# A two-block transformer step: the recurrence's triangular inverse in fp32, its gram products for both heads at once, and small moves between stages

## The chip, the cores and the metric

The kernel runs on one core of a Trainium2 chip. The metric is the device time of one launch in microseconds (us), as the median of several runs. TensorE is called PE in the rows, VectorE DVE, ScalarE ACT, GpSimd POOL and SyncE, which issues nearly all DMAs, SP. PEld is the load of matmul weights.

## What is computed

A first block (attention, convolution, routed experts) is followed by a second one with two branches, a recurrence with 16 heads of 64 and a sparse attention, and a gated feed-forward. All inputs and outputs are fp32, with 512 tokens of 1,024 features. What the change rewrites most is the recurrence:

```python
w_log = -jax.nn.softplus(-(w0 + jnp.tanh(wd) @ w2)) - 0.5
decay = jnp.exp(-jnp.exp(w_log.astype(f32)))
a = jax.nn.sigmoid(a0 + ad @ a2)
g = jax.nn.sigmoid(gd) @ g2
kk = kk / jnp.maximum(jnp.sqrt(jnp.sum(kk * kk, axis=-1, keepdims=True)), 1e-12)
k = k * (1.0 + (a - 1.0) * k_a)
y = wkv7_scan(r_h, heads(decay), k_h, v_h, -kk, kk * a_h)
y = ((y - mean) * lax.rsqrt(var + GN_EPS)).reshape(B, S, RWKV_DIM)
y = y * ln_w.astype(f32) + ln_b.astype(f32)
bonus = jnp.sum(r_h * k_h * r_k.astype(f32), axis=-1, keepdims=True) * v_h
y = y + bonus.reshape(B, S, RWKV_DIM)
return (y * g.astype(f32)).astype(z.dtype)
```

## The kernel before

Every engine has its instructions in the order in which the code writes them, with semaphores between engines; nothing is scheduled by a program. The stages follow each other in blocks with a barrier between them.

**The recurrence** (`rwkv_heads`) works on eight pairs of heads, and for each on four chunks (`NCH`) of 128 tokens. The scan in a chunk is solved in closed form. Gram products of decayed keys and receptances are made for each head and masked (`gram`, numbers 0, 1 and 2, one bank `SMALL` of PSUM for both heads in turn). One more product (`low_gram`) gives the strictly triangular matrix whose unit inverse is needed. `first_inverse` inverts blocks of two, and then six levels `s` double the block: `lx` multiplies the masked triangle by the inverse so far (the middle products, into bank `BETWEEN`, number 0), the result is evicted (`between`), `xlx` multiplies by the inverse once more from either side and adds into the banks that hold the inverse and its transpose (the growing products), and the changed parts are evicted (`grown`). There are 4 chunks × 2 heads of middle products in a level, of 128 weights by 64 columns, and twice as many growing products, in the last level as many. Everything in the inverse is held as a bf16 high part and a bf16 low part. So each product is three bf16 matmuls (`passes`: high×high, high×low, low×high), and each eviction two instructions, a cast on ScalarE and then a subtraction of it on VectorE.

Beside the inverse of pair `i` runs the `chain` of pair `i − 1`: for each chunk the right-hand side (`rhs`), `u` = inverse times it, the new state and the output `y`, in all twelve parts, two in each level. The preparation of pair `i + 1` (decays, rates, norms of keys, unit keys) and the normalization of pair `i − 2` (`centre` to `low_part`) are written between. `dense(3)` is three bf16 matmuls of 512 columns of another product, the branch gates, put wherever the inverse would wait. TensorE's order in a level is `lx`, a small item, `dense(3)`, a small item, a part of the chain, `xlx`, a small item, `dense(3)`, a part of the chain. After the eighth pair its chain runs alone between groups of 16 dense matmuls, and then its normalization.

**Ahead of it** stand `nsa_out_to_parts`, which turns the attention's output and stores it in two transfers of 1 MB, and `rwkv_squash`, a block of its own that loads three low-rank columns of z, applies tanh and sigmoid to them and loads mask tables.

**The gate weights' parts** (`GateParts`) are prepared much earlier, beside the weight chunks of `stream_product` "w_out": two chunks of the output projection, then a norm, then four chunks of queries. For each of 16 parts ScalarE casts, GpSimd subtracts, SyncE stores. `beside_chunk(c)` says which parts' casts stand on ScalarE right behind the cast (line 444) of weight chunk `c`. On ScalarE the norm between comes behind the cast of chunk 2 and its parts. A part's cast waits until the part two before it is stored.

## Time and profile before

| | us |
|---|---|
| median of three runs | 3048.85 (3046.53 to 3050.88) |
| the profiled execution | 3045.99, span 3044.2 |
| TensorE busy, of the span | 2761.3 (91%) |
| VectorE busy | 2143.8 (70%) |
| ScalarE busy | 1238.6 (41%) |
| GpSimd busy | 936.7 (31%) |

Times in the rows are us from the start of the span. A row of a timeline merges instructions of one line in sequence (x24 are 24 of them), with its start, its length and, in brackets, the idle time of the engine before it and what ended it. "128*128 128x64" are the rows and columns of the weights and the size of the result. Matmuls overlap, so what one costs is read from start to next start.

### The profile page before, as it was taken

The numbers are of one execution on the slowest core, as the hardware profiler recorded it, in microseconds if no ns is written. First come the engines' busy times: TensorE is split into PE (matmuls) and PEld (weight loads), VectorE is DVE, ScalarE is ACT, GpSimd is POOL, SyncE is SP. The second block draws the span as 40 slices with busy tenths as digits, with TensorE's granted clock in tenths as the row PEclk, the third lists the DMA queues.
The fourth block names the chain that finished last, engine by engine and source line by source line (L and its number), as shares of the span: only waits on it lengthen the run. The fifth ranks groups of instructions, "written<-read, shape, count | busy, mean of one in ns | idle before, by whom it ended". The sixth has DMA issues, their size and how long they took to land. (4 is left out here: it accounts for less than half of the span.)

```text
span 3044.2 us, 53724 instructions
## 1 busy us (share of the span) xinstructions
PE 2761.3 (91%) x20933; PEld 1742.6 (57%) x21115; DVE 2143.8 (70%) x3855; ACT 1238.6 (41%) x2050; POOL 936.7 (31%) x563
## 2 busy tenths in 40 slices
PE   8896998978999999999979999958888887889998
PEld 4443455655677777777745566636766664344444
DVE  6793469998788888888866367746667762577743
ACT  4333334478333333333340367634444432343321
POOL 0762344510555555555410222132333321000000
PEclk9657999999999999999989999978999988999999
DMA  4006434567999999999743322031111113623221
GB/s 143 28 1 220 151 118 149 178 243 276 385 374 365 365 359 358 367 364 363 260 152 95 96 74 60 16 137 35 57 34 34 35 55 125 240 83 111 84 104 49
DMA packets 277672, 513.25 MB, mean 169 GB/s; under 512 B 19376, under 2 KB 166448, under 8 KB 275312
## 3 DMA queue, kind: packets, MB, share of 16 engines
q1 hardware_dynamic: 240624, 376.48, 36.4%
q0 software_dynamic: 36864, 134.23, 11.3%
q8 instruction: 125, 2.05, 0.3%
q14 instruction: 59, 0.48, 0.1%
HBM read 445.05 MB, written 65.60 MB: 168 GB/s over the span
## 5 line engine op out<-in xcount | busy, mean ns | idle before, releaser
L1829 PE MATMUL banks<-gated_lo,v_hi 128*128 128x384 bf16 (+2 forms) x1536 | 335.0, 273 | 0.0
L1829 PE MATMUL banks<-gated_hi,v_lo 128*128 128x384 bf16 (+2 forms) x1536 | 335.0, 273 | 0.0
L1829 PE MATMUL banks<-gated_hi,v_hi 128*128 128x384 bf16 (+2 forms) x1536 | 335.0, 273 | 0.0
L1667 POOL DMA_INDIRECT gathered_u<-in_u_rows,first_tile_rows x128 | 212.3, 1659 | 299.2 <-DVE gathered_dots L1775 157.2
L1672 POOL DMA_INDIRECT gathered_v<-in_v,first_tile_rows x128 | 175.3, 1370 | 201.6 <-DVE x_tokens L1767 181.8
L2470 POOL MEMSET between<- 128x2048 bf16 x48 | 86.7, 1805 | 320.5 <-PE banks L3151 320.5
L1829 PEld LDWEIGHTS banks<-gated_hi,v_hi 128*128 128x128 bf16 x1536 | 150.2, 98 | 55.6
L1816 PE MATMUL banks<-act_hi,u_hi 128*128 128x384 bf16 x512 | 168.1, 328 | 12.0 <-DVE u_lo L1753 12.0
L1737 ACT CAST gated_hi<-gated 128x384 bf16<-128x384 f32 x128 | 65.5, 512 | 253.0 <-DVE gated L1789 242.0
L1767 DVE SCALAR_TENSOR_TENSOR x_tokens<-gathered_v,gathered_weights,x_tokens 128x1024 f32<-128x1024 f32 x128 | 164.1, 1282 | 6.1 <-issue 1.8
L1187 PE MATMUL banks<-act_hi,early_u_hi 128*128 128x384 bf16 x512 | 168.3, 329 | 0.0
L1816 PE MATMUL banks<-act_lo,u_hi 128*128 128x384 bf16 x512 | 168.1, 328 | 0.0
L1187 PE MATMUL banks<-act_lo,early_u_hi 128*128 128x384 bf16 x512 | 168.0, 328 | 0.0
L1816 PE MATMUL banks<-act_hi,u_lo 128*128 128x384 bf16 x512 | 167.9, 328 | 0.0
L1187 PE MATMUL banks<-act_hi,early_u_lo 128*128 128x384 bf16 x512 | 167.9, 328 | 0.0
L1829 PEld LDWEIGHTS banks<-gated_hi,v_lo 128*128 128x128 bf16 x1536 | 139.5, 98 | 38.9
L1775 DVE CUSTOM_DVE_ANT_0 gathered_product<-gathered_u,first_tile_normed 128x1024 f32<-128x1024 f32 x128 | 156.0, 1219 | 4.8 <-DMA gathered_u<-in_u_rows,first_tile_rows 4.8
L480 DVE TENSOR_TENSOR late_w_lo<-late_raw,late_w_hi 128x4096 bf16<-128x4096 f32 (+1 forms) x20 | 86.3, 4315 | 101.6 <-ACT late_w_hi L444 101.6
L1171 POOL TENSOR_TENSOR early_u_lo<-shared_room,early_u_hi 128x1024 bf16<-128x1024 f32 x51 | 114.3, 2242 | 124.0 <-ACT early_u_hi L1199 124.0
L1829 PEld LDWEIGHTS banks<-gated_lo,v_hi 128*128 128x128 bf16 x1536 | 139.5, 98 | 22.3
L526 PE MATMUL banks<-act_hi,late_w_hi 128*128 128x512 bf16 x345 | 131.2, 380 | 1.0 <-DVE act_lo L265 0.6
L526 PE MATMUL banks<-act_lo,late_w_hi 128*128 128x512 bf16 x345 | 131.3, 380 | 0.4
(593 smaller groups left out, 7611.2 us busy)
## 6 DMA issues: line engine op xcount, KB each, us to landing
shared_room<-in_u SPq DMA_DIRECT2D x128, 512.0 KB, 3.9
shared_hi<-in_v SPq DMA_DIRECT2D x64, 512.0 KB
shared_lo<-in_v SPq DMA_DIRECT2D x64, 512.0 KB
gate_tables<-gate_piece SPq DMA_DIRECT2D x12, 2048.0 KB, 8.6
gate_group<-gate_tables SPq DMA_DIRECT2D x32, 768.0 KB
late_raw<-in_ffn_up SPq DMA_DIRECT2D x22, 1024.0 KB, 7.2
early_gelu<-early_gelu_columns SPq DMA_DIRECT2D x64, 192.0 KB, 1.9
gelu_early_rows<-early_gelu SPq DMA_DIRECT2D x32, 384.0 KB
```

The source lines that it names most:

```text
L480: dve.tensor_tensor(lo, raw, hi, ALU.subtract).then_inc(lo_done, 1)
L526: m = pe.matmul(bank(c, j), w[:, d, cols], x[:, d0 + d, :], **flags)
L1171: eng.tensor_tensor(self.ul[:, n], self.u_raw[:, i % 4], self.uh[:, n], ALU.subtract).then_inc(self.u_lo, 1)
L1187: ins = pe.matmul(self.k.ps[:, self.bank(i), 0:DT], u[:, i % EARLY_RING, d, :], x[:, d, P:], start=m == 0, stop=m == 3 * KD - 1)
L1667: pool.indirect_dma_start(gu[:, n % GROUP, :], None, u_table, bass.IndirectOffsetOnAxis(ap=rows.index[:, 0, n:n + 1], axis=0)).then_inc(gu ...
L1672: pool.indirect_dma_start(gv[:, n % GROUP, :], None, v_table, bass.IndirectOffsetOnAxis(ap=rows.index[:, 1, n:n + 1], axis=0)).then_inc(gv ...
L1737: act.copy(wh[:, j, :], gh[:, j % 2, :]).then_inc(w_hi, 1)
L1767: dve.scalar_tensor_tensor(k.x[:, 0, :], gv[:, j, :], wts[:, slot, j:j + 1], k.x[:, 0, :], ALU.mult, ALU.add).then_inc(added, 1)
L1775: dve.tensor_tensor_reduce(prod[:], gu[:, j, :], rows.first[:], 1.0, 0.0, ALU.mult, ALU.add, dots[:, slot, j:j + 1]).then_inc(dotted, 1)
L1816: m = pe.matmul(ps[:, SCORE_BANK + j, 0:DT], u[:, j, d, :], x[:, d, P:], start=(d == 0 and n == 0), stop=(d == KD - 1 and n == 2))
L1829: m = pe.matmul(ps[:, bank, to:to + width], v[:, j, cols], w[:, j, tok:tok + width], start=start and n == 0 and to == 0, stop=stop and n = ...
L2470: steps.done("invert", pool.memset(RQ[:, s % 2], 0.0), f"zero{s}")
```

## The change

It has five parts. The inverse is held in fp32: every three bf16 passes become one fp32 matmul, every cast and subtraction one copy, on ScalarE for the first head and the middle products, on VectorE for the second head; the masks' bf16 copy and the start matrix go. The gram products of both heads are issued together, one chunk after another with the heads in turn, the second head's into bank `BETWEEN`; `lx` of the levels 3, 4 and 5 waits for the eviction of it. `rwkv_squash` is gone: its loads and activations stand at the head of `rwkv_heads`, with the tables behind the first pair's loads. The last pair is normalized chunk by chunk. The attention's parts are stored in four pieces for each half, and the gate weights' parts are spread otherwise over the chunks.

```diff
-        return {1: range(0, 6), 3: range(6, 8), 4: range(8, 12), 5: range(12, self.count)}.get(c, ())
+        return {1: range(0, 2), 2: range(2, 4), 3: range(4, 7), 4: range(7, 10), 5: range(10, self.count)}.get(c, ())
...
-        W3 = sb("inverses", [P, 2, 2, 3, NCH, P], BF16)
-        LT = sb("low_t", [P, 2, 2, NCH, P], BF16)
-        LTm = sb("low_t_masked", [P, 2, 2, 2, NCH, P], BF16)
-        RQ = sb("between", [P, 2, 2, 2, NCH, P], BF16)
-        eye = sb("inv_start", [P, 2, NCH, P], BF16)
-        rhs = sb("rhs", [P, 2, P], BF16)
+        W3 = sb("inverses", [P, 2, 3, NCH, P])
+        LT = sb("low_t", [P, 2, NCH, P])
+        LTm = sb("low_t_masked", [P, 2, 2, NCH, P])
+        RQ = sb("between", [P, 2, 2, NCH, P])
+        zeros = sb("bank_zeros", [P, S], BF16)
+        rhs = sb("rhs", [P, P])
...
+                for n in range(RZ - 3 * KD):
+                    rows = min(P, RW_COLS - (3 * KD + n) * P)
+                    sp.dma_start(low_z[0:rows, n, :], k.dram["z"][3 * KD + n, 0:rows]).then_inc(low_landed, 16)
                 load_pair(0)
+                tables.load(k, sp)
...
-                def gram(j, g, h):
-                    steps.wait("rest", "tensor", j, f"gram{g}{'ab'[h]}")
+                def gram(j, g):
+                    steps.wait("rest", "tensor", j, f"gram{g}")
                     steps.wait("chain", "tensor", j - 2, f"y{NCH - 1}")
                     mark(1 + g)
                     mask = tri[:, min(g, 1), :].unsqueeze(1).to_broadcast([P, NCH, P])
-                    rest(dve.copy_predicated(G2[j % 2][:, g, h * NCH:(h + 1) * NCH], mask, by_chunk(ps[:, SMALL, :])),
-                         f"gram{g}{'ab'[h]}")
-
-                def low_of_gram(i):
+                    for h, bank in ((1, BETWEEN), (0, SMALL)):
+                        rest(dve.copy_predicated(G2[j % 2][:, g, h * NCH:(h + 1) * NCH], mask, by_chunk(ps[:, bank, :])),
+                             f"gram{g}{'ab'[h]}")
...
+                def grown(i, s):
+                    steps.wait("invert", "tensor", i, f"xlx{s}1")
+                    out, bank = grown_parts(1, i, s)
+                    invert(dve.tensor_copy(out, bank), f"grown{s}1")
...
+                for c in CHUNKS:
+                    for part in range(max(1, 3 * c), 3 * c + 3):
+                        chain(KD - 1, part)
+                    normed_chunk(c)
+                    out_chunk(c)
...
+                def between(i, s):
                     if s > 2:
                         steps.wait("invert", "gpsimd", i, f"zero{s - 2}")
                     else:
                         steps.wait("invert", "gpsimd", i - 1, f"zero{s + 4}")
                     steps.wait("invert", "tensor", i, f"lx{s}")
-                    out, bank = between_parts(s, 0)
+                    out, bank = between_parts(s)
                     invert(act.copy(out, bank), f"between{s}")
...
-                def gram(j, g, h):
+                def gram(j, g):
                     left, right = ((kt, at2), (bt, rt2), (kt, rt2))[g]
-                    rows = slice(h * HD, (h + 1) * HD)
                     for c in range(NCH):
                         cols = slice(c * P, (c + 1) * P)
-                        ins = pe.matmul(ps[:, SMALL, cols], left[rows, cols], right[rows, j % 2, cols], start=True, stop=True)
-                    rest(ins, f"gram{g}{'ab'[h]}")
-
-                def gram_1a(j):
+                        for h, bank in ((0, SMALL), (1, BETWEEN)):
+                            rows = slice(h * HD, (h + 1) * HD)
+                            ins = pe.matmul(ps[:, bank, cols], left[rows, cols], right[rows, j % 2, cols], start=True, stop=True)
+                    rest(ins, f"gram{g}")
...
-                            for l in range(2):
-                                pe.matmul(ps[:, bank_x(h, i % 2), m * P:(m + 1) * P], W3[:, h, l, xt, m, :], eye[:, 0, 0, :],
-                                          start=False, stop=m == NCH - 1 and l == 1)
-                        for l in range(2):
-                            ins = pe.matmul(ps[:, bank_xt(h, i % 2), :], eye[:, 0, 0, :], W3[:, h, l, xt].rearrange("p m t -> p (m t)"),
-                                            start=l == 0, stop=l == 1)
+                            pe.matmul(ps[:, bank_x(h, i % 2), m * P:(m + 1) * P], W3[:, h, xt, m, :], k.ident[:],
+                                      start=False, stop=m == NCH - 1)
+                        ins = pe.matmul(ps[:, bank_xt(h, i % 2), :], k.ident[:], W3[:, h, xt].rearrange("p m t -> p (m t)"),
+                                        start=True, stop=True)
...
-                    left = LT if s == STAGES - 1 else LTm[:, s % 2]
-                    for h in range(2):
-                        steps.wait("invert", "vector", i, f"grown{s - 1}{h}" if s > 1 else f"x0{h}")
+                        left = LTm[:, s % 2]
+                    if s in (3, 4, 5):
+                        steps.wait("rest", "vector", i, f"gram{(1, 0, 2)[s - 3]}b")
+                    for h, engine in ((0, "scalar"), (1, "vector")):
+                        steps.wait("invert", engine, i, f"grown{s - 1}{h}" if s > 1 else f"x0{h}")
                         for m in range(NCH):
                             to = (h * NCH + m) * HALF
                             out = ps[:, BETWEEN, to:to + HALF].rearrange("p (n b) -> p n b", b=b)
-                            for n, (one, other) in enumerate(passes(lambda l: left[:, h, l, m, :],
-                                                                    lambda l: blocks(W3[:, h, l, 1], b, 0)[:, m])):
-                                ins = pe.matmul(out, one, other, start=n == 0, stop=n == 2)
+                            ins = pe.matmul(out, left[rows, h, m, :], blocks(W3[rows, h, 1], b, 0)[:, m], start=True, stop=True)
...
-                                for one, other in passes(lambda l: W3[:, h, l, xt, m, :],
-                                                         lambda l: blocks(RQ[:, s % 2, h, l], b, 0)[:, m]):
-                                    pe.matmul(bank, one, other, start=False, stop=True, skip_group_check=True)
+                                pe.matmul(bank, W3[:, h, xt, m, :], blocks(RQ[:, s % 2, h], b, 0)[:, m],
+                                          start=False, stop=True, skip_group_check=True)
                             bank = ps[:, bank_xt(h, slot), cols].rearrange("p (n two b) -> p n two b", two=2, b=b)[:, :, 1, :]
-                            for one, other in passes(lambda l: RQ[:, s % 2, h, l, m, :],
-                                                     lambda l: blocks(W3[:, h, l, xt], b, 1)[:, m]):
-                                ins = pe.matmul(bank, one, other, start=False, stop=True, skip_group_check=True)
+                            ins = pe.matmul(bank, RQ[:, s % 2, h, m, :], blocks(W3[:, h, xt], b, 1)[:, m],
+                                            start=False, stop=True, skip_group_check=True)
...
-                            for n, (one, other) in enumerate(passes(lambda l: W3[:, h, l, xt, c, :], lambda l: rhs[:, l, rows])):
-                                ins = pe.matmul(ps[:, CHAIN, P + h * HD:P + (h + 1) * HD], one, other, start=n == 0, stop=n == 2)
+                            ins = pe.matmul(ps[:, CHAIN, P + h * HD:P + (h + 1) * HD], W3[:, h, xt, c, :], rhs[:, rows], start=True, stop=True)
...
-                        if s == 4:
-                            gram_0b(i)
                         if s == 5:
                             turn_v(i)
                         dense(3)
                         if s == 1 and more:
                             rate_in(i + 1)
-                        if s == 2:
-                            gram_1a(i)
                         if s == 3:
                             turn_k(i)
-                        if s == 4:
-                            gram_2a(i)
                         if s == 5 and ended:
                             turn_y(i - 2)
                         if chained:
...
-                            gram_1b(i)
+                            gram_1(i)
                         if s == 3:
-                            gram_0a(i)
+                            gram_0(i)
                         if s == 4:
-                            gram_2b(i)
+                            gram_2(i)
                         dense(3)
...
-            for n, part in enumerate((hi, lo)):
-                sp.wait_ge((high, low)[n], KD)
-                sp.dma_start(k.dram["nsa_parts"][:, n], part[:]).then_inc(stored, 16)
-            sp.wait_ge(stored, 32)
+            for d in range(0, KD, 2):
+                for n, part in enumerate((hi, lo)):
+                    sp.wait_ge((high, low)[n], d + 2)
+                    sp.dma_start(k.dram["nsa_parts"][:, n, d:d + 2], part[:, d:d + 2, :]).then_inc(stored, 16)
+            sp.wait_ge(stored, 16 * KD)
```

The order of TensorE in level 4 of the first pair that has a chain beside it, from `lx` to the first growing products. L3133 is `lx`, L3038 the gram halves, L3215 the dense matmuls, L3170 and L3172 the chain's right-hand side, L3147 and L3151 `xlx`. Before:

```order
L3133 MATMUL banks<-inverses,low_t_masked 128x64 x24
L3038 MATMUL banks<-a_dec,k_dec 128x128 x4
L3215 MATMUL banks<-act_hi,gates_w 128x512
L3215 MATMUL banks<-act_lo,gates_w 128x512
L3215 MATMUL banks<-act_hi,gates_w 128x512
L3038 MATMUL banks<-r_dec,k_dec 128x128 x4
L3170 MATMUL banks<-state,a_dec 128x128
L3172 MATMUL banks<-bkv_tokens,x_tokens 128x64 x2
L3147 MATMUL banks<-between,inverses 128x4x16 x3
L3151 MATMUL banks<-inverses,between 128x4x16 x3
```

After, where the same lines of code have other numbers (L3143 is `lx`, L3223 the dense matmuls, L3179 and L3181 the right-hand side, L3155 and L3158 `xlx`):

```order
L3143 MATMUL banks<-inverses,low_t_masked 128x64 x8
L3223 MATMUL banks<-act_hi,gates_w 128x512
L3223 MATMUL banks<-act_lo,gates_w 128x512
L3223 MATMUL banks<-act_hi,gates_w 128x512
L3179 MATMUL banks<-state,a_dec 128x128
L3181 MATMUL banks<-bkv_tokens,x_tokens 128x64 x2
L3155 MATMUL banks<-between,inverses 128x4x16
L3158 MATMUL banks<-inverses,between 128x4x16
```

The 24 passes are 8 matmuls, and both gram halves are gone from between the middle and the growing products; what is left there is three dense matmuls and the right-hand side. Gram 2 of both heads now follows the growing products.

VectorE's rows of level 4 in the same pair (`x_tokens` is the room in which the grams of every second pair lie). L2612 and L2621 are the subtractions for middle and growing products, L2598 the next level's mask, L2574 the gram halves, L2629 the right-hand side's low part, L2546 the rated keys. Before:

```order
L2612 TENSOR_TENSOR between<-banks,between 128x2x16x16
L2598 TENSOR_TENSOR low_t_masked<-low_t,level_masks 128x2048
L2506 MEMSET wait_marks 128x1
L2574 COPY_PREDICATED x_tokens<-tri_masks,banks 128x512
L2506 MEMSET wait_marks 128x1
L2574 COPY_PREDICATED x_tokens<-tri_masks,banks 128x512
L2629 TENSOR_TENSOR rhs<-banks,rhs 128x128
L2621 TENSOR_TENSOR inverses<-banks,inverses 128x2x16x16 x2
L2506 MEMSET wait_marks 128x1
L2574 COPY_PREDICATED x_tokens<-tri_masks,banks 128x512
L2546 SCALAR_TENSOR_TENSOR shared_room<-shared_room 128x512
```

After (L2579 is the mask, L2590 the second head's growing products, L2558 the two gram evictions):

```order
L2579 TENSOR_TENSOR low_t_masked<-low_t,level_masks 128x1024
L2590 COPY inverses<-banks 128x2x16x16
L2489 MEMSET wait_marks 128x1
L2558 COPY_PREDICATED x_tokens<-tri_masks,banks 128x512 x2
L2529 SCALAR_TENSOR_TENSOR shared_room<-shared_room 128x512
```

Eleven instructions, three gram evictions among them, became six, with both gram evictions behind the growing products and nothing between the mask and those.

ScalarE's rows in `stream_product` "w_out", behind the cast of chunk 1. L2030 casts a part of the gate weights, L444 weight chunks 1 and 2, L216 begins the norm. Before:

```order
L444 CAST w_out_w_hi<-w_out_raw 128x4096
L2030 CAST gate_parts<-gate_parts_raw 128x1024 x6
L444 CAST shared_hi<-shared_room 128x4096
L216 ACT_TABLE_LOAD
L216 ACTIVATE norm_stats<-one_a_row 128x1
```

After:

```order
L444 CAST w_out_w_hi<-w_out_raw 128x4096
L2030 CAST gate_parts<-gate_parts_raw 128x1024 x2
L444 CAST shared_hi<-shared_room 128x4096
L2030 CAST gate_parts<-gate_parts_raw 128x1024 x2
L216 ACT_TABLE_LOAD
```

Four of six parts' casts no longer stand ahead of the cast of chunk 2; two of them stand between it and the norm.

## Rows read from the trace of the kernel before

**Rows 1.** Windows by head pair: us, then each engine's busy us, clock, DMA.

```profile
...
2390.40:2448.10 57.70, 49.49 (x664) 37.88 (x670) 42.64 (x77) 28.86 (x59) 19.40 (x13) 1.00 0.06 20
...
2505.00:2570.00 65.00, 53.10 (x286) 28.69 (x292) 14.03 (x29) 17.91 (x35) 16.98 (x8) 0.92 0.30 90
sum 539.00, PE 464.91 PEld 345.82 DVE 331.49 ACT 235.25 POOL 164.79; mean PE 51.66 PEld 38.42 DVE 36.83 ACT 26.14 POOL 18.31
```

**Rows 2.** Timeline of TensorE in head pairs: start us, us, what.

```profile
...
2256.70 0.86 PE L3133 MATMUL banks<-inverses,low_t_masked 128*128 128x64 bf16 x24
2257.40 0.63 PE L3015 MATMUL banks<-ident,z_pair 128*128 128x128 f32 x4
...
2260.18 0.39 PE L3192 MATMUL banks<-bkv_tokens,grams_t 128*128 128x64 f32 x2
2260.41 0.39 PE L3191 MATMUL banks<-u_tokens,grams_t 128*128 128x64 f32 x2
2260.63 0.39 PE L3192 MATMUL banks<-bkv_tokens,grams_t 128*128 128x64 f32 x2
...
2268.62 1.16 PE L3103 MATMUL banks<-a_dec,b_dec 64*128 64x128 f32 x16
2269.71 1.12 PE L2995 MATMUL banks<-z_low_rank,low_rank_w 128*128 128x512 f32 x2
2270.77 1.12 PE L2996 MATMUL banks<-z_low_rank,low_rank_w 32*128 32x512 f32 x2
...
2273.59 0.38 PE L3111 MATMUL banks<-inv_start 128*128 128x512 bf16 x1
...
2275.78 0.38 PE L3215 MATMUL banks<-act_hi,gates_w 128*128 128x512 bf16 x1
...
2306.59 1.16 PE L3038 MATMUL banks<-a_dec,k_dec 64*128 64x128 f32 x8
```

**Rows 3.** Waits of TensorE in the seventh head pair.

```profile
...
PE banks L3015 <- DVE shared_room L2537: 2.0, 1, 2.0
PE banks L3038 <- DVE grams_t L2574: 1.7, 1, 1.7
PE banks L3038 <- ACT kk_norms L2798: 1.0, 1, 1.0
PE banks L3011 <- ACT shared_room L2784: 0.9, 1, 0.9
```

**Rows 4.** Groups of VectorE in the same pair: busy us, mean ns, idle before.

```profile
...
L2621 DVE TENSOR_TENSOR inverses<-banks,inverses 128x512 bf16<-128x512 f32 x10 | 6.7, 690 | 4.3 <-ACT inverses L2848 4.3
```

**Rows 5.** Around the second norm: TensorE's wait, then VectorE's and ScalarE's timelines.

```profile
...
PE banks L246 <- DVE first_tile_normed L238: 16.4, 1, 16.4
...
273.96 0.69 DVE L2075 TENSOR_TENSOR x_tokens<-banks,x_tokens 128x512 f32<-128x512 f32 x1 [3.92 <-PE banks L528]
...
281.67 1.04 ACT L2030 CAST gate_parts<-gate_parts_raw 128x1024 bf16<-128x1024 f32 x1 [1.80 <-DMA gate_weight_parts<-gate_parts]
...
289.32 3.60 ACT L444 CAST shared_hi<-shared_room 128x4096 bf16<-128x4096 f32 x1
292.94 1.28 ACT L216 ACT_TABLE_LOAD   x1
...
298.01 1.06 ACT L219 ACTIVATE peer_queries<-x_tokens 128x1024 f32<-128x1024 f32 x1 [3.58 <-DVE x_tokens L2075]
```

**Rows 6.** SyncE's issues and TensorE's first dense matmul at the stage's start.

```profile
...
1984.60 0.32 SPq L3939 DMA_DIRECT2D nsa_out_parts<-nsa_q_lo  x1
1991.88 1.27 SPq L2128 DMA_DIRECT2D z_low_rank<-z_columns  x3
...
2002.44 0.43 SPq L2396 DMA_DIRECT2D kept_x<-x_tokens  x1
...
2011.88 0.63 PE L3215 MATMUL banks<-act_lo,gates_w 128*128 128x512 bf16 x1 [0.36 <-issue]
```

**Rows 7.** TensorE's first matmul after the stage.

```profile
...
2580.69 0.61 PE L526 MATMUL banks<-shared_hi,late_w_hi 128*128 128x512 bf16 x1 [11.12 <-DVE late_w_lo L190]
```

292 lines of the change are left out of this document (152 added, 140 removed).

## The prediction

> **What bounds the kernel now.** The page says only that TensorE is busy for 91% of the whole, so I went at once to the stage that the diff rewrites, the eight head pairs of the recurrence, from 2031.0 to 2505.0 us. The busy time by windows [rows 1] is the first view: eight pairs take 539.0 − 65.0 = 474.0 us. The seventh, the only one at the full clock, takes 57.7 us with TensorE busy for 49.5 and idle for 8.2, VectorE busy for 42.6 and ScalarE for 28.9. So TensorE's queue sets the time; VectorE, which makes the low halves of every eviction, is close behind, and what its evictions cost is part of those 8.2 us.
>
> The second view is the timeline of TensorE inside a pair [rows 2]. I read it by starts, since the ends of pipelined matmuls are modelled. The 24 bf16 matmuls of a level's middle products start at 2256.70 and the next work at 2257.40: 0.70 us, 0.029 each. An fp32 product of 128x128 weights with 64 columns stands there as two records. Such products follow each other at 2260.18, 2260.41 and 2260.63: 0.22 to 0.23 us each, although their columns are no more than those of the bf16 matmuls. An fp32 product with 512 columns takes 2270.77 − 2269.71 = 1.06. So at 64 columns the cost is not the columns: eight times fewer of them cost only five times less. The third view, TensorE's waits in that pair [rows 3], names four: 2.0 for the unit keys on VectorE, 1.7 for the first half of a gram product to leave the one small bank, 1.0 for a square root and 0.9 for a sigmoid on ScalarE, 5.6 of the 8.2; the other 2.6 are short waits below these.
>
> **The change, part by part.** *fp32 inverse, TensorE's work.* Three bf16 passes (0.088) become one fp32 product (0.223, from [rows 2]); each product costs 0.135 more.
> - Middle products: six levels of 8, 0.70 becomes 1.78: +6.5 a pair.
> - Growing products: five levels of 16, 1.40 becomes 3.57, and a last level of 8: 10.8 + 1.1 = +11.9.
> - u in the chain: four chunks of 2: +1.1.
> - First inverse: now 2275.78 − 2273.59 = 2.19 [rows 2]. After, for each head a 512-column bf16 matmul (0.22), four fp32 products of 128 columns (0.22 each; the trace has no price below this for a load of new fp32 weights) and one fp32 product of 512 columns (1.06): 2.17, twice: +2.1.
>
> The sum is +21.6 us a pair. The Trainium skill's page "FP8 and Floating Point Precision", section "TensorE Precision Notes", says that true FP32 makes four passes through the array. As an estimate by that page, 64 columns would take 4 × 64 / 2.4 GHz = 0.107 us, hardly more than three bf16 passes, and the whole kernel would come out near 2980. The page "TensorE: Matmul & The Clock Gate", section "Weight-path perf modes", says that the fast weight load is not there for FP32, which would make the load the price; by that, the trace agrees (0.22 measured).
>
> *Gram products.* Now each of three has two halves, one head each, through the same bank: 8 records in 1.16 us [rows 2] and then a wait for VectorE. After, the heads alternate on the two halves of the rows and write two banks. That is the form of the product at 2268.62, 16 records in 1.16 us. Six of about 1.1 become three: −3.2. Net work: +18.4.
>
> *Waits.* An eviction of 512 columns takes VectorE 0.69 [rows 4]. Before, each of middle, growing and first products has a cast on ScalarE and then a subtraction on VectorE; after, one copy, the heads on different engines. The 1.7 goes with the second half. The 1.0 goes, because the growing products of level 2 (3.57) now stand between the norms and the gram product that waits for their root. The 0.9 stays: the same sigmoid with the same three dense matmuls ahead. Of the 2.0 I keep 0.6: VectorE has to evict two gram halves (1.5), make the wide norms and one mask before it reaches the unit keys, but TensorE now arrives 1.1 later. The 2.6 of small ones were mostly the two-step evictions; I keep 1.0. A new wait is set by the second bank: the middle products of levels 3 to 5 wait until VectorE has taken the second head's gram. Behind the growing products stand the gram (1.1), three dense matmuls (0.65) and a piece of the chain; VectorE needs 1.1 and one eviction of 0.7, some 0.2 less than that with its handoff, so I cost it at nothing; without its cover it costs up to 0.7 three times a pair. What is queued behind that wait is all of TensorE. So 8.2 idle becomes 2.5: −5.7.
>
> A pair at full clock goes from 57.7 to 70.4, +12.7. Eight are +101.6; the first has no chain beside it: −1.1. Eight times 57.7 is 461.6, so the lower clock and the rest of the differences cost 12.4 now (the mean clock of the seventh pair is 1.00 [rows 1]); with fewer holes I take 8 of it back. Stage: **+92**, bounds +68 (all 8.2 idle gone and the 12.4 too) and +146 (no wait and no clock saved).
>
> *VectorE, ScalarE, GpSimd.* They lose evictions or keep them; masks have half the elements in fp32. They end under half busy in a longer pair. At nothing, since TensorE covers them.
>
> *Gate parts of weights.* This is the largest gain, and lies at 260 to 300 us. TensorE waits 16.4 us [rows 5] for the first normed tile. On ScalarE, the cast of the third weight chunk (289.32) stands behind six gate-part casts, which wait for stores (281.67 is the fourth); after, behind two. Its other condition, the end of the first chunk's products, is there at 273.96. From cast to the norm's square were 298.01 − 289.32 = 8.7; so 282.7. ScalarE however first does parts three and four: 281.67 + 1.04 = 282.7, then a table load (1.28 at 292.94) with its first use: 284.2. From square to TensorE's start were 284.29 + 16.41 − 298.01 = 2.7: 286.9 for 300.7. **−14**, bounds 0 and −19 (the clock, low after the hole, too). The two more parts beside the last chunk lie under its products, which last well beyond them.
>
> *Start of the stage.* From the last store of the attention parts (1984.60) to the first load of the stage (1991.88) are 7.3 us [rows 6]; the last piece is a quarter as big: −3. Then 20.0 us to the first dense matmul (2011.88): a block of its own for the squashing, then another. After it is one block; SyncE has 14 transfers of 0.42 (three in 1.27) and more to issue ahead of the residual's store, some 6.7 us in all, where this store now comes 10.6 us after the first load, at 2002.44; the 9.4 from there to the dense matmul, in which the residual and the first gate weights pass, stay: −4. Together **−7**, bounds −2 and −12.
>
> *End.* TensorE idles 11.1 us until the next stage [rows 7]. The last pair's normalization goes by chunks of 128 columns: some eight steps of 0.69 shrink to 0.3, only the last chunk's lie behind the dense matmuls: **−3**, bounds 0 and −5.
>
> Sum: 92 − 14 − 7 − 3 = +68. The profiled execution took 3046.0 (span 3044.2 and 1.8 around it), so 3114 of its kind; the median of the runs is 2.9 above it: **3117 us**.
>
> **The rivals.** (1) The weight loads hide after all, and an fp32 product costs its columns: 1.06 / 8 = 0.13 us. Then a pair's work rises by 5.0 instead of 18.4 with the waits gone as before, and the kernel is at 3117 − 8 × 13.4 = 3010. This is the case on the faster side; there are 144 such products in a pair, and the sign turns where one costs less than 0.16. For it: the clean ratio of columns. Against it: the products at 2260.18 to 2260.63 in [rows 2], the same shape in the same stage. 5%.
> (2) The clock. The windows [rows 1] show a mean of 1.00 in the seventh pair and 0.92 in the last stretch, after holes in TensorE's work. The new products have columns for 1.06 / 8 = 0.13 us of their 0.22 [rows 2], so that even a TensorE that never waits works with holes. If a third of the stage's time passed at 1.2 GHz, of its two levels, the stage would take 563 / (1 − 1/6) = 676 us instead of 563: 3230. For it: such products for 5.4 us of each level. Against it: dense matmuls of 512 columns stand twice in each level, and the idle time falls. The same page, section "The HAM clock gate", says that activity releases the throttle and idle stretches bring it back; which side these products are on, no row of this trace shows. 10%.
> (3) No wait goes: the new bank's wait, and evictions that come late because ScalarE now has all of the middle products, keep idle time at 8.2 a pair: +46, 3163. For it: one bank more is shared. Against: every eviction chain is one step shorter and 1.1 to 2.2 us more work covers it. 12%.
> (4) The side gains fail to come (the stores and loads only move the wait): +24, 3141. 8%.
> (5) More hides than I think, 3050 to 3085: 5%.
>
> **How the numbers follow.** My own case has 60%, 3090 to 3140. From below, (1) is left out; from above, (2) for the most part. The range 3078 to 3168 takes in (3), (4) and half of (5): about 8 in 10 and a little more. A measurement here can tell about 0.2% (6 us) from no change. Faster: (1) and a sliver of (5), 0.05; within 0.2%: 0.01; slower: 0.94.
>
> **What the profile would show.** Pairs of about 70 us; middle products of a level 1.8 and growing ones 3.6 by starts; fp32 records of the inverse 0.11 apart; no wait for a gram half or an inverse's low part; VectorE about 31 us busy a pair; TensorE's hole before the first normed tile 2 to 4 us instead of 16.4; the first dense matmul about 13 us after the stage's first load. I am wrong if records of the inverse are closer than 0.08 us (1), if the granted clock in a pair is below 0.9 (2), or if TensorE idles more than 5 us a pair (3).

## The result and the profile after

The changed kernel takes 3100.73 us (median of 4 runs, 3087.43 to 3115.2) where the kernel before takes 3049.86 (4 runs): a ratio of 1.0162, interval 1.011 to 1.0214. It is slower by 1.6%, inside the range that was predicted and 16 us below the forecast. The profiled execution took 3103.2 us, its span is 3101.4, 57.2 more than that of before. The four runs differ by 28 us, and the granted clock goes with them: a mean of 0.948 in the one of 3087.43 us and 0.938 in the one of 3115.2.

The page's first part for the changed kernel: the busy time of TensorE rose by 133 us, that of VectorE fell by 66.

```profile
PE 2894.7 (93%) x19963; PEld 1873.0 (60%) x19963; DVE 2078.3 (67%) x3718; ACT 1207.8 (39%) x1995; POOL 887.4 (29%) x563
```

The windows of the changed kernel, each from one pair's first inverse to the next one's (the columns are those of [rows 1]); the last line is the eighth pair and all behind it:

```profile
2014.78:2073.93 59.15, 57.55 (x435) 45.04 (x434) 25.54 (x39) 20.06 (x33) 12.59 (x12) 1.00 0.09 30
2073.93:2150.93 77.00, 75.81 (x524) 63.83 (x523) 26.84 (x45) 24.11 (x48) 12.49 (x12) 0.87 0.11 34
2150.93:2218.97 68.04, 66.64 (x527) 55.88 (x526) 32.62 (x56) 25.02 (x51) 13.12 (x12) 1.00 0.12 38
2218.97:2295.19 76.22, 74.82 (x527) 63.27 (x526) 32.72 (x56) 25.23 (x51) 12.70 (x12) 0.89 0.11 34
...
2363.24:2431.29 68.05, 66.65 (x527) 55.89 (x526) 32.64 (x56) 25.09 (x51) 13.14 (x12) 1.00 0.13 38
...
2499.34:2637.40 138.06, 113.68 (x774) 82.23 (x772) 51.75 (x101) 37.84 (x83) 22.68 (x14) 0.93 0.25 78
```

A pair at full clock is now 68.05 us, against 57.7 [rows 1], with TensorE idle for 1.4 of them against 8.2. Four of six whole pairs with a chain beside them are alike to 0.01 us; the other two are 9.0 and 8.2 us longer, at a mean clock of 0.87 and 0.89.

TensorE's timeline in that pair, level 2, with the middle products first, then two of the sixteen growing products and the gram with heads in turn, then the dense matmul behind it:

```profile
2379.07 1.95 PE L3143 MATMUL banks<-inverses,low_t_masked 128*128 128x64 f32 x16
2380.86 1.01 PE L3049 MATMUL banks<-head_ones,shared_room 128*128 128x2 f32 x8
...
2383.66 0.39 PE L3155 MATMUL banks<-between,inverses 128*128 128x64 f32 x2
2383.88 0.39 PE L3158 MATMUL banks<-inverses,between 128*128 128x64 f32 x2
...
2387.32 1.16 PE L3059 MATMUL banks<-r_dec,b_dec 64*128 64x128 f32 x16
2388.42 0.39 PE L3223 MATMUL banks<-act_hi,gates_w 128*128 128x512 bf16 x1
```

Eight middle products take 2380.86 − 2379.07 = 1.79 us, 0.224 each; sixteen growing ones from 2383.66 to the gram take 3.66, and the gram 1.10, where each of its two halves took 1.09 before (2306.59 to 2307.68, in the kernel before). TensorE's waits in the same pair, all of them:

```profile
PE banks L3029 <- ACT shared_room L2787: 0.9, 1, 0.9
PE banks L3033 <- DVE shared_room L2520: 0.2, 1, 0.2
PE banks L3101 <- ACT bkv_tokens L2825: 0.2, 1, 0.2
```

Of the waits of [rows 3] the sigmoid's 0.9 is left. The wait for the unit keys is 0.2 instead of 2.0; no wait for a gram stands there, neither the old one for a half nor a new one ahead of the middle products.

Ahead of the stage, ScalarE's timeline and TensorE's first transpose of the second norm, which answer to [rows 5]:

```profile
275.40 3.61 ACT L444 CAST shared_hi<-shared_room 128x4096 bf16<-128x4096 f32 x1 [9.30 <-PE banks L528]
278.99 1.05 ACT L2030 CAST gate_parts<-gate_parts_raw 128x1024 bf16<-128x1024 f32 x1
...
288.14 1.12 PE L246 MATMUL banks<-ident,first_tile_normed 128*128 128x128 f32 x4 [2.48 <-DVE first_tile_normed L238]
```

The third chunk's cast begins at 275.40 instead of 289.32, and its wait is for TensorE's products of the first chunk, no longer for six casts. The first transpose begins 12.6 us earlier. SyncE at the start of the recurrence, and TensorE's first matmul after the stage, which answer to [rows 6, 7]:

```profile
1969.92 0.32 SPq L3952 DMA_DIRECT2D nsa_out_parts<-nsa_q_lo  x1
1973.91 1.27 SPq L2381 DMA_DIRECT2D z_low_rank<-z_columns  x3
...
2637.43 0.61 PE L526 MATMUL banks<-shared_hi,late_w_hi 128*128 128x512 bf16 x1 [9.38 <-DVE late_w_lo L190]
```

From the last store to the first load are 4.0 us instead of 7.3.

### The profile page after: what moved, and what is told of

Its sections match the earlier page's. It is cut to its first block and busy times, and to the rows that moved or that the text cites. A ratio compares the mean times of both kernels' runs of the same rounds, so it can differ in the third digit from the quotient of the medians.

```text
span 3101.4 us, 51382 instructions
## 1 busy us (share of the span) xinstructions
PE 2894.7 (93%) x19963; PEld 1873.0 (60%) x19963; DVE 2078.3 (67%) x3718; ACT 1207.8 (39%) x1995; POOL 887.4 (29%) x563
## 5 line engine op out<-in xcount | busy, mean ns | idle before, releaser
L2590 DVE COPY inverses<-banks 128x512 f32<-128x512 f32 (+1 forms) x48 | 31.1, 648 | 216.7 <-PE banks L3158 216.7
L2455 POOL MEMSET between<- 128x1024 f32 x48 | 45.7, 952 | 440.5 <-PE banks L3158 440.5
L3158 PE MATMUL banks<-inverses,between 128*128 128x64 f32 x768 | 143.0, 281 | 0.0
```

The costliest lines, as they stand in the source:

```text
L3158: ins = pe.matmul(bank, RQ[:, s % 2, h, m, :], blocks(W3[:, h, xt], b, 1)[:, m], start=False, stop=True, skip_group_check=True)
```

## The experiments

Twelve more runs were made, one of them of the changed kernel again. They stand in three groups, each with the kernel before on the same chip (medians of 3055, 3051 and 3059 us), so kernels of different groups are compared by their ratios to it. Where a pair is given in us, it is from one first inverse to the next in the profiled execution. "Lost to the clock" is (1 − mean granted clock) times length, summed over the seven intervals from first inverse to first inverse; it is an upper bound, since not all work slows with the clock.

**The fp32 inverse alone** (before, with this part of the diff only).

> The kernel before with only the inverse in fp32; grams in halves, the block for the squashing, the stores and the gate weights' parts as before. If an fp32 product costs 0.22 us whatever its columns, the products add 19 to 21 us to a pair, the gram halves' wait of 1.7 us and the one of 1.0 us for the root stay: a pair of about 74 us at full clock, 8 x 14 more than before, and 3155 to 3165 us in all. If the gram products in turn gave nothing, and all of the change beside the inverse is the 21 us gained ahead of the stage, this kernel stands 21 us above the changed one: about 3122.

Measured: 3207.83 us, ratio 1.0495 (1.0457 to 1.0532): 43 us above the top of the higher forecast. The windows show why:

```profile
2259.25:2337.02 77.77, 75.39 (x527) 63.09 (x526) 33.79 (x59) 25.40 (x51) 12.70 (x12) 0.93 0.10 33
2337.02:2426.47 89.45, 88.09 (x528) 74.37 (x527) 33.85 (x59) 24.77 (x50) 12.69 (x12) 0.79 0.07 20
```

TensorE is idle for 1.4 to 2.4 us a pair, so the fp32 inverse by itself removes most of the waits; the 1.7 us for a gram half is 0.2. Longer products and evictions of one step both came with it, and which of them did this was not separated. What I had left out is the clock. The first three pairs take 70.1, 75.3 and 76.2 us, and the next four alternate between 77.8 and 89.4, with mean clocks of 0.93 and 0.79. No whole pair is at full clock; the seven intervals lose 64 us to it.

**The side moves alone.**

> The kernel before with the gate weights' parts spread, the squashing folded in, the stores in pieces and the last pair by chunks; the inverse in three bf16 passes and the grams in halves. If the gains before the stage add up as the two traces show (15.4 until the recurrence begins, 5.8 at its start, 2 at its end), 3024 to 3030 us. If they are given back at the next wait, 3045 or more.

Measured: 3031.94 us, ratio 0.9926 (0.9894 to 0.9958), 23 below the kernel before on that chip, which is 5 us slower than in the result above. They add up and are not given back.

**All but the inverse**: side moves and grams in turn, the inverse in three passes.

> The changed kernel with the inverse in three bf16 passes: the sides and the grams in turn stay. If fp32 products are what costs and the grams gain 3.3 us of products and up to 2.7 us of waits a pair, a pair is 52 to 54 us and the whole 2980 to 2995. If the second head's gram in the bank of the middle products makes a wait once the products are short again (three dense matmuls and one eviction are all that covers it), pairs stay at 56 to 58 and the whole is 3010 to 3025.

Measured: 2975.19 us, ratio 0.9736 (0.97 to 0.9772). It is 5 us below the lower forecast. A pair is 54.2 us, at a mean clock of 0.97, and 53.8 at full clock. It has the wait that the second rival of this run foresaw, in TensorE's waits of one pair:

```profile
PE banks L3175 <- DVE grams_t L2565: 1.6, 1, 1.6
PE banks L3059 <- ACT shared_room L2815: 0.9, 1, 0.9
PE banks L3063 <- DVE shared_room L2527: 0.8, 1, 0.8
```

The first line is `lx` waiting for the second head's gram to leave the bank. It is there, and the gain is larger all the same. A part of the gain is clock: the seven intervals lose 12 us to it here and 32 in the kernel with the side moves alone.

**The gate weights' parts put back.**

```diff
-        return {1: range(0, 2), 2: range(2, 4), 3: range(4, 7), 4: range(7, 10), 5: range(10, self.count)}.get(c, ())
+        return {1: range(0, 6), 3: range(6, 8), 4: range(8, 12), 5: range(12, self.count)}.get(c, ())
```

> The changed kernel with the gate weights' parts beside the chunks as before. If the hole of 16.4 us before the second norm comes from ScalarE's six casts ahead of the third weight chunk, it is back and the time is 13 to 15 us above the changed kernel's: about 3114. If the hole was given back by later work, it is the changed kernel's time: 3101.

Measured: 3116.47 us, ratio 1.0194 (1.016 to 1.0228). The intervals of this and of the changed kernel overlap, so the times alone only point to the 13 us; the profiled spans do it: 3114.7 against 3101.4, and every pair of the stage is as long as in the changed kernel (77.0, 68.0, 76.2, 68.0, ...), only 13.4 us later.

**The wait ahead of the fall of the clock.** In the changed kernel both long pairs fall to half clock within some 2 us of the 0.95 us wait for the sigmoid in level 1. Two kernels cover or widen it, beside the changed kernel once more.

```diff
-DENSE_AT = [6] + [3] * 12
+DENSE_AT = [6, 5, 3, 1] + [3] * 9
...
+                        if chained and s == 1:
+                            chain(i - 1, 0)
                         if s == 1 and more:
                             rate_in(i + 1)
```

That covers it; `[6, 1, 3, 5] + [3] * 9` without the added lines widens it (in both, `dense(3)` behind `lx` reads its count from the list).

> The changed kernel once more, beside the next two. 3087 to 3115 as before, with the pairs at 68.0 us where the clock stays full and one to three pairs at 76 or 77 where it falls behind the wait for the sigmoid in level 1.

> The changed kernel with the wait of 0.95 us for the sigmoid in level 1 covered by the chain's right-hand side and two dense matmuls from level 2. If the clock falls because of that wait at the end of a stretch of fp32 products, no pair is at 76 any more and the whole is 8 x 0.9 plus some 17 us below the changed kernel: about 3077. If the fp32 products alone make the clock fall, the falls stay and it is 5 to 7 us below: about 3094.

> The changed kernel with that wait made longer by two dense matmuls (0.43 us) that go to level 2. By the wait alone 8 x 0.43 = 3.5 us: 3104. If the wait is what makes the clock fall, most pairs are at 76 or more: 3101 + 5 x 8 + 3 = 3145. If the fp32 products are the cause, 3104.

Measured: 3102.28 us (1.0152, 1.0099 to 1.0205), 3100.05 (1.0155, 1.0118 to 1.0191) and 3143.39 (1.0287, 1.0247 to 1.0326). The changed kernel had three long pairs this time, 77.0, 76.2 and 73.0 us. Windows of the kernel with the wait covered, a pair with a fall and one without:

```profile
2138.30:2215.43 77.13, 74.81 (x527) 63.44 (x526) 32.72 (x56) 25.14 (x51) 13.14 (x12) 0.89 0.10 33
2282.60:2349.77 67.17, 66.59 (x527) 56.03 (x526) 32.61 (x56) 24.56 (x50) 13.13 (x12) 1.00 0.09 27
```

Of the kernel with the wait widened, a typical pair and the longest:

```profile
2303.27:2378.01 74.74, 72.91 (x527) 61.04 (x526) 32.71 (x56) 24.75 (x50) 12.70 (x12) 0.91 0.07 24
2452.92:2540.19 87.27, 84.07 (x527) 70.80 (x526) 32.70 (x56) 25.32 (x51) 12.70 (x12) 0.78 0.04 13
```

A pair without a fall loses the 0.9 us, as expected, but two pairs still fall, and the time is the changed kernel's. These two have another wait, which the other pairs don't have. With the dense matmuls dealt out otherwise, TensorE comes there too early to the bank of the dense product, which ScalarE has still to evict (L2888):

```profile
2154.76 0.38 PE L3223 MATMUL banks<-act_hi,gates_w 128*128 128x512 bf16 x1 [1.74 <-ACT gates_out L2888]
...
2157.83 1.81 PE L3049 MATMUL banks<-head_ones,shared_room 128*128 128x2 f32 x8
```

The second row took 1.01 at full clock; the clock fell between the two. So the edit removed one wait and brought another, and it doesn't refute the theory of the wait. With the sigmoid's wait longer (1.38 us for 0.95) every pair falls, and 3143 is close to the 3145 of that theory. The traces of all ten runs with an fp32 inverse say the same. In their seven intervals from first inverse to first inverse the clock falls 35 times, and each fall begins between the start of a TensorE wait of 0.7 to 1.8 us and 3 us after its end. The only four intervals with no wait of 0.4 us or more are those of 66.3 and three times 67.2 us in the kernel with the wait covered, and none of them falls. Four are few, since a wait of about 0.95 does not bring a fall every time: in the five profiles with the stage of the changed kernel 11 of 35 intervals fall and 24 don't. That a wait takes part in each fall rests on the timing of the 35, and no run here takes every wait away.

**The price of a product by itself.** Rows of products behind the last pair of the changed kernel, with no wait in them (`w` weights, `x` the columns that stream).

```diff
+                    for _ in range(count):
+                        pe.matmul(out, w, x, start=True, stop=True)
```

> The changed kernel with rows of products behind its last pair, 24 of each, on the unit matrix: fp32 with 128 weight columns and 16, 64, 128, 256 and 512 result columns, fp32 with 64 and 32 weight columns and 64 result columns, bf16 with 64 and 256. If the load of fp32 weights is the price, 0.22 us each for 16, 64 and 128 columns, 0.53 for 256, 1.06 for 512, and 0.22 or less with fewer weight columns; if columns are, 0.03, 0.13, 0.27, 0.53 and 1.06. bf16: 0.029 and 0.11.

> The changed kernel with rows of fp32 products behind its last pair, each row behind 100 bf16 matmuls of 256 columns (11 us), which leave the clock full: 64, 2 and 128 result columns with 128 weight columns, 64-row weights of one head, then both heads' in turn, then 64 weight columns. By the last such rows 0.22 us for the first three, 0.22 for one head's, 0.11 to 0.14 in turn, 0.12 for 64 weight columns. If fp32 products by themselves make the clock fall, the row of 64 columns ends at 0.43 us each with no gap in it, and the row of 2 columns too; if only gaps do, all stay at full clock.

Both kernels do more work than the changed one (3161.67 and 3259.46 us in their one run), so only their rows count. In the first, the windows of the rows of 16, 64, 128, 256 and 512 columns, then of 64 and 32 weight columns, 24 products each (the columns are busy PE, PEld, DVE, ACT, POOL, the clock, DMA):

```profile
2621.30:2629.80 8.50, 8.50 (x50) 8.50 (x50) 1.28 (x4) 0.30 (x1) 0.00 (x0) 0.62 0.01 2
2629.80:2640.00 10.20, 10.20 (x49) 10.20 (x50) 0.00 (x0) 0.00 (x0) 0.00 (x0) 0.50 0.00 0
2640.00:2647.20 7.20, 7.20 (x50) 7.20 (x50) 0.00 (x0) 0.00 (x0) 0.00 (x0) 0.74 0.01 2
2647.30:2657.60 10.30, 10.30 (x50) 9.08 (x49) 0.00 (x0) 0.00 (x0) 0.00 (x0) 1.00 0.00 0
2657.60:2678.30 20.70, 20.70 (x49) 8.93 (x47) 0.00 (x0) 0.00 (x0) 0.00 (x0) 1.00 0.00 0
2678.30:2681.20 2.90, 2.90 (x49) 2.87 (x48) 0.00 (x0) 0.00 (x0) 0.00 (x0) 1.00 0.02 6
2681.20:2684.04 2.84, 2.84 (x51) 2.71 (x48) 0.00 (x0) 0.00 (x0) 0.00 (x0) 1.00 0.00 0
```

In the second, TensorE's timeline; every row of fp32 stands between two of 100 bf16 matmuls:

```profile
2641.00 14.40 PE L3301 MATMUL banks<-ident 128*128 128x64 f32 x128
2655.24 11.08 PE L3301 MATMUL banks<-bank_zeros 128*128 128x256 bf16 x100
2666.16 24.12 PE L3301 MATMUL banks<-ident 128*128 128x2 f32 x128
...
2702.70 14.46 PE L3301 MATMUL banks<-ident 128*128 128x128 f32 x128
...
2728.00 14.55 PE L3301 MATMUL banks<-ident 64*128 64x128 f32 x128
2742.49 11.09 PE L3301 MATMUL banks<-bank_zeros 128*128 128x256 bf16 x100
2753.51 14.56 PE L3301 MATMUL banks<-ident 64*128 64x128 f32 x256
2768.00 11.09 PE L3301 MATMUL banks<-bank_zeros 128*128 128x256 bf16 x100
2779.02 7.68 PE L3301 MATMUL banks<-ident 128*64 128x64 f32 x128
```

By starts, 64 products of 64 columns take 2655.24 − 2641.00 = 14.24 us, 0.22 each, and 64 of 128 columns take 14.29: the same. With 256 columns a product is 10.3 / 24 = 0.43 us and with 512 it is 0.86. With 64 weight columns and 64 result columns it is 2.9 / 24 = 0.12. So up to 128 columns the load of the 128 weight columns is the price, and above it the columns are. With 32 weight columns a product of 64 result columns still takes 0.12 (2.84 / 24), no less than with 64: there the columns are the price already (0.43 / 4 = 0.11). The 64-row weights of one head cost the same 0.226 each as full ones (14.49 / 64, to the bf16 row behind), and twice as many in turn between the halves take the same 14.49: 0.113 each. That is what the change does to the grams. The Trainium skill's page "TensorE: Matmul & The Clock Gate", section "Why this matters for your kernels", says that products on distinct groups of rows run at the same time; by that, the trace agrees (0.226 and 0.113).

The row of 2 columns shows the clock. It has no gap, yet 64 products take 23.97 us: the windows give it a mean clock of 0.57, and the bf16 row behind it (12.57 us against 10.92) starts at the low level and comes back. The first 3.49 us hold some 16 products, 0.22 each at full clock, and the other 20.48 us 48 products, 0.43 each at half.

```profile
2641.00:2655.24 14.24, 14.24 (x131) 14.24 (x129) 0.00 (x0) 0.00 (x0) 0.00 (x0) 1.00 0.01 1
...
2666.16:2669.65 3.49, 3.49 (x34) 3.49 (x33) 0.00 (x0) 0.00 (x0) 0.00 (x0) 1.00 0.00 0
2669.65:2690.13 20.48, 20.48 (x98) 20.48 (x98) 0.00 (x0) 0.00 (x0) 0.00 (x0) 0.50 0.00 1
2666.16:2690.13 23.97, 23.97 (x130) 23.97 (x129) 0.00 (x0) 0.00 (x0) 0.00 (x0) 0.57 0.00 1
2690.13:2702.70 12.57, 12.57 (x102) 10.64 (x102) 0.00 (x0) 0.00 (x0) 0.00 (x0) 0.86 0.00 1
```

The row of 64 columns, in this kernel behind bf16 work, kept the full clock for its 14.24 us. In the first kernel the same products stood behind a row of 16 columns in which the clock had fallen, 2 us into the row and right behind a wait of 2.3 us, and they ran at 0.50 to their end. So products of the inverse's form did not lower the clock by themselves in the one row and did not raise it in the other. These are single rows. Up to their last pair both kernels are the changed one, and in their profiles other pairs fall: the second (77.0 us) and third (73.0) in the first kernel, the fourth (73.0) and sixth (77.8) in the second.

**Grams head by head**, still in two banks and one item.

```diff
-                    for c in range(NCH):
-                        cols = slice(c * P, (c + 1) * P)
-                        for h, bank in ((0, SMALL), (1, BETWEEN)):
+                    for h, bank in ((0, SMALL), (1, BETWEEN)):
+                        for c in range(NCH):
+                            cols = slice(c * P, (c + 1) * P)
```

> The changed kernel with the gram products of the first head ahead of those of the second, still into two banks and as one item. If the gram's gain is that heads in turn halve its products' price, and longer stretches of such products make the clock fall, three grams cost 1.1 us more each (8 x 3.3 = 26 us) and the falls come back as in the kernel with the fp32 inverse alone: 3150 to 3180. If the gain was only the waits between the halves, 3101.

Measured: 3129.06 us, ratio 1.0238 (1.0213 to 1.0262), 23 to 26 above the changed kernel by the ratios. A pair at full clock is 69.7, so 1.65 longer and not 3.3. Three pairs fall (77.0, 77.9 and 73.0), as many as in the second profile of the changed kernel, so the falls did not come back. A gram, both heads, takes 1.65 us by starts in this kernel (2469.68 to the second dense matmul at 2471.55, less 0.22 for the first, whose record is missing), against 1.09 with the heads in turn and 2 × 1.09 as two halves before. Where one head follows the other without a break, some products of the two already start together: three pairs of records are 4 to 6 ns apart. So of the 3.3 us a pair that the grams gained, the order of the heads gives one half and the single item the other. Between the fp32 inverse alone and the changed kernel lie 84 us beside the side moves (3208 − 23 − 3101). The stage takes 76 of them, and of these 8 × 3.3 = 26 are the grams' products and about 45 what is lost to the clock (64 against 18). Why the clock falls so much more with the grams in halves is not shown.

**Dense matmuls between the growing products.**

```diff
                         invert(ins, f"xlx{s}{h}")
+                        if h == 0:
+                            dense(2)
...
-                        dense(3)
+                        dense(1)
```

> The changed kernel with two of the three dense matmuls behind the growing products put between the two heads of these, so that no stretch of fp32 products is longer than about 2 us; the work is the same. If the length of a stretch makes the clock fall, no pair is at 76 us any more: 3080 to 3085. If it is the mean over a longer time, or the wait in level 1, the pairs are as before: 3101.

Measured: 3135.52 us, ratio 1.0232 (1.0185 to 1.0278), where one theory gave 3080 and the other no change. The intervals of this ratio and of the changed kernel's touch; in the profiles the stage is 29 to 34 us longer than in the two of the changed kernel, and 53 us are lost to the clock against 18 and 24. The longest pair:

```profile
2149.95:2235.51 85.56, 82.99 (x518) 72.47 (x526) 32.60 (x56) 25.19 (x51) 12.70 (x12) 0.78 0.10 30
```

A pair at full clock is the same but for 0.3 us (68.3). Four pairs fell, two of them for longer (85.6 and 82.7 us), and each within 2.1 us of the end of the sigmoid's wait. That a stretch of fp32 products has to be long for a fall is refuted; that dividing the dense matmuls keeps the clock from coming back is only a reading of this one kernel.

**The version that beats both**: three passes, grams in turn, side moves, the scan earlier on VectorE and the chain's first part ahead of the sigmoid's wait.

```diff
-                        if s == 2:
-                            if more:
-                                scan(i + 1)
+                        if s == 1 and more:
+                            scan(i + 1)
```

> The changed kernel with the inverse in three bf16 passes, VectorE's scan moved from level 2 to level 1, where it has 2 us of idle time, and the chain's first part ahead of the wait for the sigmoid. If the wait of 1.6 us for the gram in level 3 comes from VectorE being late by the scan, and the sigmoid's 0.9 is half covered, 2975 - 7 x 1.4 - 7 x 0.45 = 2962. If VectorE is simply full, the waits move on and it is 2975.

Measured: 2960.63 us (2959.37 to 2963.09), ratio 0.9687 (0.9664 to 0.971). A pair at full clock is 52.0. The longest of TensorE's waits in such a pair:

```profile
PE banks L3062 <- DVE shared_room L2527: 1.5, 1, 1.5
...
PE banks L3174 <- issue: 0.6, 1, 0.6
PE banks L3058 <- ACT shared_room L2814: 0.5, 1, 0.5
```

Of the sigmoid's 0.9 the forecast half is left. Ahead of `lx` in level 3, where the 1.6 for the gram was, 0.6 is left, for which the profile names nothing. The unit keys are waited for 1.5, as in the one whole pair at full clock with all but the inverse. Such a pair is 1.75 us shorter (53.77 to 52.02) for the 1.85 forecast, and the time is the one forecast. The agreement of the total is in part luck: less is also lost to the clock, 3 us for 12, which the forecast did not count.

## Why the prediction came out as it did

**The price of an fp32 product was right, and decided it.** 0.22 us taken from other products of the same shape is 0.224 in the inverse. Middle products are 1.79 a level for 1.78, records 0.11 apart. By starts to the next work, without idle time, middle, growing and u products take 32.4 us in the pair at full clock (144 × 0.224 = 32.3) and took 14.0 before: they add 18.4 for 19.5. The difference lies on the side of before, where 144 × 0.088 is only 12.7. Rival (1), a price of 0.13 by columns, is shown wrong by the rows of 2, 64 and 128 columns at one price. That the load is the price is shown by 64 weight columns at half of it. As an estimate by the four passes of the Trainium skill's page "FP8 and Floating Point Precision", section "TensorE Precision Notes", 4 × 256 / 2.4 GHz is 0.43 us and 512 columns are 0.85; by that, the trace agrees from 128 columns on (0.22, 0.43 and 0.86) and not at 64 (0.22 for 0.107).

**First inverse: +2.1 predicted, +1.75 measured** (3.94 for 2.19). The product with 512 columns there takes 0.86, as in the row of 512 columns above, and not the 1.06 of the low-rank products. What makes those longer no run separates.

**Waits: the term was undersized.** A full-clock pair grew by 10.3, not 12.7. By the profile's page its idle time fell by 6.8 (8.2 to 1.4) where I had 5.7. I had kept 1.0 of short waits and 0.6 of the unit keys; 0.2 and 0.2 are left. The grams' products gave what was forecast, 3.3 for 3.2 (six halves of 1.09 by starts, three grams of 1.09). So 1.1 of the 2.4 that were too much is the waits, 1.1 the products of the inverse and the rest the first inverse.

**The clock: right in total, by luck.** I took 8 us back. In the seven intervals before lost 28 us to the clock and the changed kernel 18, or 24 in its second profile. The 12.4 from which the 8 were taken was less than half of what before lost, since the first pair, short for want of a chain, had hidden part of it in my sum; and the 8 had no row behind it. Before lost some in nearly every pair; the first of its intervals is

```profile
2035.99:2090.59 54.60, 46.84 (x565) 33.59 (x570) 34.00 (x56) 24.18 (x41) 19.35 (x12) 0.87 0.11 33
```

against 1.00 after, so this pair grew by 4.6 only. After, all is lost in two falls. Rival (2) was priced at a third of the stage. The clock that it feared is near: two falls of 8 to 9 us here, and 64 us in the kernel with the fp32 inverse alone. Its mechanism, products that lower the clock without a wait, is shown for 2 result columns and not for the inverse's 64, whose row kept the full clock; in the stage each fall stands beside a wait. Its sign, a clock below 0.9 in a pair, came in two pairs (0.87 and 0.89), but before had two such intervals as well (0.87 and 0.89), so this sign could not tell. That the changed kernel's runs scatter over 28 us is the clock, by the mean of each run (0.938 to 0.948 of about 3,100 us is 31); only the profiled runs show in which pairs.

**Side moves: right.** −14.7 until the last store of the attention's parts (1984.60 to 1969.92) for −14, of which −12.6 stand at the norm already, then −6.5 to the first inverse for −7, and 1.7 less idle at the stage's end for −3 (what is left there is a wait for the cast of the next stage's weights, not for the normalization). From the first load to the second of the dense matmuls, the one that [rows 6] shows, are 17.0 us, the 20.0 less 3; the 13 that the list of signs gave did not fit the text's own −4 and was a slip.

**Sum:** 77.9 from the first inverse to the next stage (544.7 before, 622.6 after), where the terms gave 92 − 3; −21.2 ahead of it for −21; 0.5 behind it. That is 11 of the 16 us that the forecast was too high. The other 5 are no term: I put the median 2.9 above the profiled execution, as it was before, and it came 2.5 below. Rivals (3) and (4) didn't come. The wait of (3) exists only where the products are short: 1.6 us a pair with three passes, none with fp32.

**What the parts are worth.** The side moves give 23 us. With them, the new grams give 57 more in three passes (3032 to 2975), about 20 of them clock, and the fp32 inverse then takes 126 (2975 to 3101; 127 to 130 by the ratios). The change bundles two gains of 80 us with one loss that is larger.

What stays open: why a wait of 0.95 us brings a fall of the clock in one pair and not in the next one of the same program. Pairs two and four fell in three profiles of this stage and others in two more (two and three; four and six), so the place is not fixed by the code, and no kernel here tells what decides it.

## What to carry to other kernels

Price an fp32 product with 128 weight columns by a row of its own shape: up to 128 result columns it costs as much as with 128 (0.22 us here), and three bf16 passes over 64 columns, 0.088, are two and a half times cheaper. Where two heads use half of the rows each, put their products in turn and into two banks. And before a change that trades short dense matmuls for narrow ones, look at the granted clock by stretches, since busy TensorE is not proof of a full clock, and read the waits just ahead of each fall. When an edit is meant to remove a wait, look whether it brought another before you call the theory refuted. And time each part of a bundle alone.

## What the runs showed of the hardware that was not expected

- A TensorE without any gap can fall to 1.2 GHz: 64 fp32 products of 2 result columns took 23.97 us, with 0.57 as their mean clock; the same count of 64 columns took 14.24 at 1.00.
- In one row each, fp32 products of 64 columns held the level that they found: 0.50 for 10.2 us behind a fallen row, 1.00 for 14.24 us behind bf16 work.
- Waits of 0.7 to 1.8 us stand beside all 35 falls of the clock in the pairs with an fp32 inverse, and the four intervals without a wait of 0.4 us have none; about 0.95 us brought a fall in 11 of 35 intervals of the changed kernel's stage, 1.3 to 1.4 in seven of seven.
- The price of a narrow fp32 product is the load of its weight columns (0.224 with 128, 0.12 with 64) until its result columns cost more (still 0.12 with 32 weight and 64 result columns), and half-row products in turn run two in the time of one (0.113 against 0.226).
